# Prompt attention: value products on four column groups of 32, row sums as a full 128 x 512 product, division ahead of the turn

## What was changed

The value products of a head go as two products of 32 output rows each, so the two heads make four column groups of 32. The row sums are made by 32 columns of ones as the stationary operand and `acc` as the moving one, on the same four column groups; the sums then stand in all rows of a 128 x 512 bank, in the layout of `po`. VectorE inverts this whole bank, which then is free for the next item, and multiplies `po` by it out of PSUM into `os`. TensorE turns `os`, one half batch later than before, and ScalarE copies the turned tile to `o`. The semaphore `o_copied` is renamed `o_scaled`.

```diff
     PREP = 4
     TURN = 3
     MX = -3e38
+    PART = B_HD // 2
...
-        rinv, o = s.sb("rinv", [P, 2, QT, 2]), s.sb("o", [P, SLOTS, NP, CPP])
+        rinv, o = s.sb("rinv", [P, CB]), s.sb("o", [P, SLOTS, NP, CPP])
+        ones = s.sb("ones", [P, PART])
...
                     else:
-                        pe.wait_ge(o_done, 2 * before + which[0] + 1)
...
                     if GROUPS[2 * bt][1] == 0 and unit >= 2:
-                        pe.wait_ge(o_copied, unit - 1)
+                        pe.wait_ge(o_scaled, unit - 1)
                     for n in range(4 * bt, 4 * bt + 4):
                         (b, kt), e = GROUPS[n // 2], n % 2
                         at = off(b, kt)
-                        ins = pe.matmul(po[unit % 2][HOME[e], at:CB], v[:, slot, kt, HOME[e]], prob[:, (j * N + n) % PROBS, at:CB],
-                                        start=(kt == 0), stop=(kt == QT * (b + 1) - 1))
+                        for part in range(2):
+                            rows = slice(e * B_HD + part * PART, e * B_HD + (part + 1) * PART)
+                            ins = pe.matmul(po[unit % 2][rows, at:CB], v[:, slot, kt, rows], prob[:, (j * N + n) % PROBS, at:CB],
+                                            start=(kt == 0), stop=(kt == QT * (b + 1) - 1))
                     ins.then_inc(weighed, 1)
 
-                def turn_out(j, b):
+                def sum_up(j, b):
                     unit, item = 2 * j + b, ("sums", b)
                     pe.wait_ge(summed, j * N + (2 * QT, N)[b])
+                    pe.wait_ge(made, 5)
                     bank_free(j, item)
                     for e in range(2):
-                        for m in range(QT):
-                            ins = pe.matmul(bank(j, item)[:, 2 * m + e:2 * m + e + 1], acc[:, unit % 2, e, m * P:(m + 1) * P], ones[:, :], start=True, stop=True)
+                        for part in range(2):
+                            rows = slice(e * B_HD + part * PART, e * B_HD + (part + 1) * PART)
+                            ins = pe.matmul(bank(j, item)[rows, :], ones[:, :], acc[:, unit % 2, e, :], start=True, stop=True)
                     ins.then_inc(sums_ready, 1)
-                    pe.wait_ge(o_copied, unit + 1)
+
+                def turn_out(j, b):
+                    unit = 2 * j + b
+                    pe.wait_ge(o_scaled, unit + 1)
                     if unit:
                         pe.wait_ge(o_done, unit)
                     for m in range(QT):
@@ -2098,7 +2107,6 @@
                     elif j + 1 < B_PAIRS:
                         scores(j + 1, n - N)
 
-                ones = g.one
                 fill(BEFORE)
...
-                            if half == 0:
-                                if bt == 0 and j:
-                                    turn_out(j - 1, 1)
-                                if bt in SUMS_BATCH:
-                                    turn_out(j, SUMS_BATCH[bt])
+                            finish = sum_up if half == 0 else turn_out
+                            if bt == 0 and j:
+                                finish(j - 1, 1)
+                            if bt in SUMS_BATCH:
+                                finish(j, SUMS_BATCH[bt])
                             fill(fillers(j, 2 * bt + half))
                         weigh(j, bt)
+                sum_up(B_PAIRS - 1, 1)
                 turn_out(B_PAIRS - 1, 1)
...
                 def copy_out(j, b):
-                    unit = 2 * j + b
-                    act.wait_ge(weighed, j * BATCHES + (2, BATCHES)[b])
-                    if unit >= 2:
-                        act.wait_ge(o_turned, unit - 1)
-                    act.activation(os[:, unit % 2, :], po[unit % 2][:, :], ACT.Copy).then_inc(o_copied, 1)
+                    unit, slot = 2 * j + b, j % SLOTS
+                    act.wait_ge(o_turned, unit + 1)
+                    if b == 0 and j >= SLOTS:
+                        act.wait_ge(stored[slot], 16 * (j // SLOTS))
+                    act.activation(o[:, slot, QT * b:QT * (b + 1), :], ot[:, :, :], ACT.Copy).then_inc(o_done, 1)
...
-                            if half == 0:
+                            if half == 1:
                                 if bt == 0 and j:
                                     copy_out(j - 1, 1)
                                 if bt in SUMS_BATCH:
...
                 def scale_out(j, b):
-                    unit, slot = 2 * j + b, j % SLOTS
+                    unit = 2 * j + b
                     dve.wait_ge(sums_ready, unit + 1)
-                    dve.reciprocal(rinv[:, unit % 2, :, :], bank(j, ("sums", b))[:, 0:2 * QT].rearrange("p (m e) -> p m e", e=2)).then_inc(inverted, 1)
+                    dve.reciprocal(rinv[:, :], bank(j, ("sums", b))[:, :]).then_inc(inverted, 1)
                     dve.wait_ge(inverted, unit + 1)
-                    dve.wait_ge(o_turned, unit + 1)
-                    if b == 0 and j >= SLOTS:
-                        dve.wait_ge(stored[slot], 16 * (j // SLOTS))
-                    dve.tensor_tensor(o[:, slot, QT * b:QT * (b + 1), :].rearrange("p m (e d) -> p (m e) d", d=B_HD),
-                                      ot[:, :, :].rearrange("p m (e d) -> p (m e) d", d=B_HD),
-                                      spread(rinv[:, unit % 2, :, :].rearrange("p m e -> p (m e)"), B_HD), ALU.mult).then_inc(o_done, 1)
+                    dve.wait_ge(weighed, j * BATCHES + (2, BATCHES)[b])
+                    if unit >= 2:
+                        dve.wait_ge(o_turned, unit - 1)
+                    dve.tensor_tensor(os[:, unit % 2, :], po[unit % 2][:, :], rinv[:, :], ALU.mult).then_inc(o_scaled, 1)
...
                 dve.memset(mx[:, :, :, :], MX).then_inc(made, 1)
-                dve.wait_ge(made, 4)
+                dve.memset(ones[:, :], 1.0).then_inc(made, 1)
+                dve.wait_ge(made, 5)
```

More of the change, by code:

```diff
@@ L1872, in fox_prompt @@
         neg, mrow = s.sb("neg", [P, 2, 2, NP], fp32r), s.sb("mrow", [2 * NP, 2, P])
-        rinv, o = s.sb("rinv", [P, 2, QT, 2]), s.sb("o", [P, SLOTS, NP, CPP])
+        rinv, o = s.sb("rinv", [P, CB]), s.sb("o", [P, SLOTS, NP, CPP])
+        ones = s.sb("ones", [P, PART])
         (k_loaded, q_loaded, nc_loaded, turned, high_done, low_done, copied, filled, made, ones_made, zeroed, max_ready, max_done, neg_done,
-         top_done, m_turned, m_copied, scores_ready, exp_done, weighed, summed, sums_ready, o_copied, o_turned, inverted, o_done) = (
+         top_done, m_turned, m_copied, scores_ready, exp_done, weighed, summed, sums_ready, o_scaled, o_turned, inverted, o_done) = (
             s.sem(n) for n in ("k_loaded", "q_loaded", "nc_loaded", "turned", "high_done", "low_done", "copied", "filled", "made", "ones_made",
                                "zeroed", "max_ready", "max_done", "neg_done", "top_done", "m_turned", "m_copied",
-                               "scores_ready", "exp_done", "weighed", "summed", "sums_ready", "o_copied", "o_turned", "inverted", "o_done"))
+                               "scores_ready", "exp_done", "weighed", "summed", "sums_ready", "o_scaled", "o_turned", "inverted", "o_done"))
         selected = s.sem("selected")
@@ L2006, in bank_free @@
                     else:
-                        pe.wait_ge(o_done, 2 * before + which[0] + 1)
+                        pe.wait_ge(inverted, 2 * before + which[0] + 1)
                 def prep(j, n):
```

## The computation

```python
def fox_attend(q, k, v, cum_q, cum_k, q_pos):
    s = jnp.einsum('bqhd,bkhd->bhqk', q, k).astype(jnp.float32) * (B_HD ** -0.5)
    s = s + cum_q.transpose(0, 2, 1)[..., :, None] - cum_k.transpose(0, 2, 1)[..., None, :]
    mask = q_pos[:, None] >= jnp.arange(k.shape[1])[None, :]
    p = jax.nn.softmax(jnp.where(mask, s, -jnp.inf), axis=-1)
    return jnp.einsum('bhqk,bkhd->bqhd', p.astype(v.dtype), v)
```

## Where the time went without the edit

| what | before |
|---|---|
| median of 3 runs | 3444.3 us (3444.2 to 3449.24) |
| the profiled execution's span | 3435.8 us |
| prompt attention, 2024 to 2317 us of the span | 293.0 us |
| TensorE busy in it, and idle | 272.64 us, 20.36 us |
| VectorE, ScalarE, GpSimd busy in it | 148.33, 130.45, 189.21 us |
| TensorE clock granted in it | 0.96 of full speed |

### Profiler output for the unedited kernel

One profiled execution on the slowest core, in us unless ns is written; L12 is line 12 of the kernel. 1 busy time (PEld: TensorE's weight loads), 2 busy tenths in 40 slices (PEclk: granted clock), 3 DMA queues, 4 the chain that ended last, 5 costly groups with the idle time before them and its releaser, 6 DMA issues. The chain is left out here.

```text
span 3435.8 us, 43009 instructions
## 1 busy us (share of the span) xinstructions
PE 3190.5 (93%) x17074; PEld 2745.6 (80%) x17074; DVE 1204.9 (35%) x1952; ACT 598.0 (17%) x1204; POOL 1201.9 (35%) x683
## 2 busy tenths in 40 slices
PE   7999875999999999989999969997699999999999
PEld 6788554799999999977788746665489999999998
DVE  3110356533222323345144065533343233222333
ACT  3111221210000000022121134443212000000000
POOL 4330234532334332324244046661243333343330
PEclk9999567999999999999999969998899999999999
DMA  4321634211111111112132143417531111111111
GB/s 136 106 77 56 149 96 159 80 37 37 37 61 37 49 37 37 43 39 89 63 102 89 49 103 78 103 38 277 203 128 37 37 37 37 52 46 49 37 37 55
DMA packets 186787, 259.16 MB, mean 75 GB/s; under 512 B 34292, under 2 KB 124248, under 8 KB 186664
## 3 DMA queue, kind: packets, MB, share of 16 engines
q1 hardware_dynamic: 154648, 190.60, 18.2%
q10 hardware_dynamic: 30096, 61.62, 4.9%
q0 software_dynamic: 1920, 5.24, 0.4%
HBM read 198.95 MB, written 50.48 MB: 73 GB/s over the span
## 5 line engine op out<-in xcount | busy, mean ns | idle before, releaser
L858 PE MATMUL B_bank<-B_xth,B_w 128*128 128x384 f32 x1056 | 353.0, 334 | 0.0
L858 PE MATMUL A_bank<-A_xth,A_w 128*128 128x384 f32 x1056 | 353.0, 334 | 0.0
L860 PE MATMUL B_bank<-B_xtl,B_w 128*128 128x384 f32 x1056 | 352.9, 334 | 0.0
L860 PE MATMUL A_bank<-A_xtl,A_w 128*128 128x384 f32 x1056 | 352.9, 334 | 0.0
L859 PE MATMUL B_bank<-B_xth,B_w 128*128 128x384 f32 x1056 | 352.8, 334 | 0.0
L859 PE MATMUL A_bank<-A_xth,A_w 128*128 128x384 f32 x1056 | 352.8, 334 | 0.0
L61 POOL TENSOR_TENSOR A_w1h<-A_raw_a,g_one 128x1024 fp32r<-128x1024 f32 (+1 forms) x43 | 104.1, 2420 | 551.8 <-PE A_bank L886 323.4
L642 PE MATMUL A_bank<-A_w1h,A_xth 128*128 128x512 f32 x576 | 225.4, 391 | 0.0
L644 PE MATMUL A_bank<-A_w1h,A_xtl 128*128 128x512 f32 x576 | 224.2, 389 | 0.0
L643 PE MATMUL A_bank<-A_w1l,A_xth 128*128 128x512 f32 x576 | 224.1, 389 | 0.0
L958 DVE TENSOR_TENSOR g_x<-B_bank,g_x 128x512 f32<-128x512 f32 x198 | 137.0, 692 | 211.3 <-PE B_bank L886 211.3
(11 more groups left out here) (444 smaller groups left out, 6562.9 us busy)
## 6 DMA issues: line engine op xcount, KB each, us to landing
frun_v<-in_cache_v_dram SPq DMA_DIRECT2D x8, 2048.0 KB, 8.9
qkvo<-A_wide ACTq DMA_DIRECT2D x54, 256.0 KB, 2.0
A_raw_a<-in_w_in_a_dram SPq DMA_DIRECT2D x24, 512.0 KB, 3.7
A_raw_b<-in_w_gu_dram SPq DMA_DIRECT2D x11, 1024.0 KB
A_raw_a<-in_w_down_dram SPq DMA_DIRECT2D x11, 1024.0 KB, 4.9
B_raw_b<-in_w_gu_dram SPq DMA_DIRECT2D x11, 1024.0 KB
B_raw_a<-in_w_down_dram SPq DMA_DIRECT2D x11, 1024.0 KB, 4.8
A_raw_a<-in_w_gu_dram SPq DMA_DIRECT2D x10, 1024.0 KB
```

The source lines that it names most:

```text
L858: pe.matmul(banks[j][:, :], h[:, f, k], xth[:, k, self.thirds[j]], start=(k == 0), stop=False)
L860: ins = pe.matmul(banks[j][:, :], h[:, f, k], xtl[:, k, self.thirds[j]], start=False, stop=(k == KC - 1))
```

## On the chip

The kernel now needs 1.2% more time.

With the change the kernel takes 3480.22 us (median of 4 runs, 3472.68 to 3491.57) against 3444.25 us before. These medians are 36.0 us apart; the ratio on record, from the comparable runs of both kernels, is 1.0117 of the time before, 95% interval 1.0101 to 1.0133, which is 35 to 46 us slower.

A forecast was written before the change was run, and what follows sets the result against it. TensorE's program order was taken to bound the prompt attention (busy 272.6 of 293 us). Reciprocal waits 36 plus value products 9, minus sums 15 and division waits 6, gave 24 us slower: 3468 us, 3440 to 3490 in 8 of 10.

The forecast's parts named there:

- The reciprocal's price: VectorE's reciprocal in the prompt attention, grown from 128x8 to 128x512, should take 3.35 us, at 6.2 ns an element.
- TensorE then stands about 2.2 us: At unit ends with fillers behind, TensorE waits 2.2 us for the reciprocal to free the third bank; 13 units, 29 us.
- The two fillers ahead of the wait: TensorE has two more fillers for the other two banks, about 1.2 us, before it stands waiting for the reciprocal.
- VectorE already waits for the sums, so it starts at once: At a unit's end VectorE was expected to be idle, so the 3.35 us reciprocal would start without delay.
- The last three units: Two units wait about 2 us each for the scaled output; the last has the whole reciprocal in its tail, 3 us.
- the third bank: TensorE fills the other two banks, then stands about 2.2 us until the reciprocal frees this one.
- Value products "about 9 us slower": Sixteen half-width records a burst: long bursts stay level, short ones cost about 0.4 us more for issuing; about 9 us slower.
- Row sums, 15 us off: Eight 512-column records on four groups take about 0.95 us instead of sixteen records' 1.89; 16 x 0.94 = 15 us saved.
- The waits for the division, 6 us off: TensorE's 5.8 us of waits for the division go, as the bank comes free at the reciprocal.
- The way to the other side: TensorE's 20 us idle time and reordered fillers swallow most of the reciprocal wait; about 3430 us; faster by over 0.2%: 0.12.

## Looking back

### Why the prediction was right in direction and range, and low in size

The prediction was 3468 us, 3440 to 3490, slower with a chance of 0.79. Measured were 3480.22 us; the kernel became 35 to 46 us slower where 24 were forecast. That the sum came this near is in part luck: the waits were put some 14 us too low and the lower clock at nothing, while 9 us were put in for the value products, a cost that no run shows, and a fall of TensorE's waits for the low parts of the queries, from 6.8 to 1.1 us, was left out.

**The reciprocal's price: right.** It was worked out from reciprocals of 8 and 144 elements as 3.35 us for 128 x 512 (their slope gives 3.34); the trace of the kernel after has 3.357 us, 16 times. This is the main cause of the measured outcome, and it is shown: with a copy (0.69 us) in place of the reciprocal and all else of the change kept, the kernel took 3439.06 us, 0.9993 of the time before (0.9983 to 1.0002). The Trainium skill, in "VectorE: DVE Perf Modes", section "Walkthrough: the 8-slice pipeline in each mode", says that the reciprocal is an iterative divide with a repeat count of 8. The trace agrees in that an element of it is many times dearer than one of a simple operation, about six times: (3357 - 1053) / (512 - 144) = 6.26 ns an element, against (685 - 291) / (512 - 128) = 1.03 ns for the maxima over 512 and 128 columns in the kernel before.

**"TensorE then stands about 2.2 us", in 13 units, 29 us: the mechanism right, the term too small.** It was 39.2 us in 13 waits, 3.0 us each. Two steps were off. The two fillers ahead of the wait were put at 1.2 us, for which no row stood; in seven of the 13 units they kept TensorE busy for 0.65 us of the reciprocal, and it waited 2.85 us. And "VectorE already waits for the sums, so it starts at once" failed in the other six: there VectorE was still on earlier work, the reciprocal started 0.7 us after the sums (once 2.0 us), and most of the fillers ran before it, so that TensorE waited 2.98 us (once 4.3). The last three units, which have no fillers behind them, waited 10.7 us for the scaled output where 7 were forecast.

**That the third bank is what ties TensorE to the reciprocal: too narrow.** TensorE's items use three PSUM banks in turn, and the prediction let it wait until the reciprocal frees the bank of the sums. The profile names this bank, and that is the place where the wait shows, not what it hangs on. With the sums copied out first, so that the bank came free early, the kernel took 3507.84 us, and TensorE stood 48.9 us for the scaled tile that it turns. With the turn also moved one batch back it took 3499.37 us, and TensorE stood 53.7 us for the fillers that VectorE had not yet worked off. TensorE's stream needs one result of VectorE after another, and 3.36 us put into VectorE's order come out as waits at whichever of these comes first.

**Value products "about 9 us slower": wrong.** Four column groups with twice the records took as long as two: in TensorE's groups 76.7 us against 78.1 us, and with the value products alone changed the kernel took 1.0010 of the time before (0.9996 to 1.0025). The step that failed is that issuing bounds the short bursts, with 0.4 us a burst, and 2.6 us for the rest, that no row showed; 0.86 us against 0.87 shows that it doesn't.

**Row sums, 15 us off: nearly right in TensorE, worth little to the kernel.** Their products fell from 29.9 to 17.0 us. But even with the reciprocal replaced by a copy the kernel was only level with before: TensorE came earlier to VectorE's maxima and stood 12.9 us for them instead of 2.5.

**The waits for the division, 6 us off: they went, as forecast.**

**Left out: the granted clock.** TensorE's products other than the sums and the value products were busy for 193.2 us where they had been for 180.0. Most of this is the clock: busy time times one minus the granted clock, an estimate from the two traces, is 13.3 us before and 24.7 us after (part of this may be chance, as it was 20.5 us with only the value products changed). But little of it is a cost of its own. With products put into the 13 waits for the bank, so that TensorE was not idle there, the clock averaged 0.96, and the kernel took 3479.43 us all the same, since TensorE then waited for VectorE's maxima and low parts of the queries, 16.1 us instead of 3.6. What the clock did cost shows in the time from one pair's sums to the next pair's: in the middle of the stretch 41.0 us where 1.7 us were lost to it, 42.4 to 42.7 us where 3.4 were, in two of five pairs.

**The way to the other side, that idle time swallows the wait, about 3430 us: it did not come.** TensorE's idle time rose from 26.8 to 65.6 us. Not even without the reciprocal's length was 3430 us reached.

### What to carry to other kernels

Before a per-row factor is spread over a whole tile, price the operation that makes it per element and not per instruction: here the tile of inverses cost 3.15 us more a unit on an engine that had been busy only half of the time. Of the 42.7 us that 16 copies in its place are shorter, some 40 came out as time of the kernel. An engine with idle time is not a free one, if the bounding engine's fixed order needs one result of it after another; look for how long it may be absent at one go. And a named wait tells where the order stopped, not what it hangs on: freeing the named resource moved the wait to the next place twice, while shortening the operation took it from 49.9 to 7.2 us.

### What the runs showed of the hardware

A reciprocal on VectorE in fp32 is paid per element: 208 ns for 8 elements in each of 128 partitions, 1053 ns for 144, 3357 ns for 512, where a copy of 512 took 692 ns.

Four column groups of 32 stream side by side: eight records of 512 columns for the sums took 1.07 us on four groups, where eight value records took 1.94 us on two. The Trainium skill, in "TensorEngine Tiling (Array Packing)", section "Performance Considerations", gives 2x column tiling for a stationary operand of 64 columns and 4x for one of 32. The trace agrees, in that the same number of records took little more than half the time. It is no gain to split 64 columns into two groups of 32 where both have to stream the same operand: sixteen records took the 1.92 us that eight had taken (1.94).

A wait of TensorE of 2.98 us was followed in the kernel after by 7.20 us at a granted clock of 0.53, in which a value burst took 2.97 us; with products in that wait the clock stayed at 1.00 behind it and the burst took 1.71 us. Which waits bring the clock down was not settled: behind another wait of the kernel after, of 2.85 us, it stayed at 1.00, and in the kernel before the same burst took 3.18 us at 0.54 behind a wait of only 1.21 us.
